# Hybrid decoder step, feed-forward part: the four weight sums of each Strassen pair move from VectorE to GpSimd, in the order first, third, second, fourth

### What is the reference?

```python
D_MODEL = 2048
D_FF = 4 * D_MODEL

def hybrid_layer(x, ...):
    ...
    x = x + jnp.einsum('btc,cd->btd', mix, w_out)
    hf = jnp.einsum('btd,df->btf', rms_norm(x, g_ffn), w_up)
    x = x + jnp.einsum('btf,fd->btd', jnp.square(jax.nn.relu(hf)), w_down)
    return x, k, v, logf, new_buf, h_T
```

### Which lines change?

GpSimd gets a loop over the chunks 1 to 15 that makes all four sums of both pairs. The third sum is made ahead of the second, the semaphore count that ScalarE waits for follows that order, and VectorE's calls of the four sums are gone. The waits ahead of each sum stay of the same kind.

```diff
             accumulate(0, KD // 2 - 2)
+
+            def add_block(dst, src):
+                pool.tensor_tensor(RB[dst], RB[dst], RB[src], ALU.add).then_inc(f_sum, 1)
+
+            with pool.Fori(1, NC) as c:
+                for j in range(2):
+                    b = BLOCKS[j]
+                    for r in (1, 2):
+                        pool.wait_ge(f_raw[b[r]], load_count(c, 5 * j + 3 - r))
+                    add_block(b[1], b[2])
+                    pool.wait_ge(f_raw[b[0]], load_count(c, 5 * j))
+                    pool.wait_ge(f_sum, 4 * pair_count(c, j) + 1)
+                    add_block(b[2], b[0])
+                    pool.wait_ge(f_lo, op_count(c, PROD * j + 1) + 1)
+                    add_block(b[1], b[0])
+                    pool.wait_ge(f_lo, op_count(c, PROD * j + 3) + 1)
+                    pool.wait_ge(f_sum, 4 * pair_count(c, j) + 3)
+                    add_block(b[3], b[1])
             pool.wait_ge(up_done, UPS * (NC - 1))
...
                 if i < UPS and i % PROD in (1, 2, 4, 5):
-                    act.wait_ge(f_sum, 4 * pair_count(c, i // PROD) + {1: 1, 2: 2, 4: 3, 5: 4}[i % PROD])
+                    act.wait_ge(f_sum, 4 * pair_count(c, i // PROD) + {1: 1, 4: 2, 2: 3, 5: 4}[i % PROD])
...
                 ring_lo(c, g + 3)
-                sum_3(c, j)
...
                 combine(c, j, quarter(j, 0, 1), quarter(j, 1, 0), 2, 3)
-                sum_4(c, j)
                 ring_lo(c, g + 5)
...
                 ring_lo(c, g + 7)
-                if j == 0:
-                    sum_1(c, 1)
                 quarter_lo(c, j, 0)
...
                     ring_lo(c, g + 8)
-                    sum_2(c, 1)
                 quarter_lo(c, j, 1)
...
                     if d == DOWNS - 2:
-                        sum_1(c + 1, 0)
                         ring_lo(c + 1, 0)
                     if d == DOWNS - 1:
                         ring_lo(c + 1, 1)
                     if d == DOWNS - 1:
                         add_rows(c, d, 0)
-                        sum_2(c + 1, 0)
```

More of the change, by code:

```diff
@@ L1587, in quarter_lo @@
                 hidden_lo(c, 2 * j + m, half[s], CF + 2 * CF * (c - 1) + 4 * j + n + 1)
[L1589 to L1612, removed]
             def combine(c, j, dst, src, bank, products_done):
```

### Where does the old version spend its time?

The page is one execution under the profiler, slowest core; times in us unless marked ns, Lnnn a source line. Parts: engine busy times, 40 slices in busy tenths (PEclk is TensorE's granted clock), DMA queues, the critical chain, the costliest instruction groups (busy, mean ns, idle before and its releaser), DMA issues.

```text
span 2355.3 us, 50247 instructions
## 1 busy us (share of the span) xinstructions
PE 2288.4 (97%) x19990; PEld 2218.2 (94%) x19990; DVE 1605.8 (68%) x2034; ACT 853.7 (36%) x1194; POOL 156.8 (7%) x196
## 2 busy tenths in 40 slices
PE   7999999999999999999999999999999999999996
PEld 6999898989888999999999999999999999999985
DVE  7259888988884598666566566566566566566553
ACT  5223443344354333243243243243333233233244
POOL 0011111111104031000000000000000000000012
PEclk8999999999999999999999999999999999999998
DMA  7358999889875342333333343343343343343332
GB/s 242 95 177 255 315 320 315 300 296 317 304 277 197 103 133 65 99 110 97 117 117 87 116 125 82 114 125 89 107 126 95 100 134 96 91 133 100 94 111 82
DMA packets 386828, 368.47 MB, mean 156 GB/s; under 512 B 12243, under 2 KB 350580, under 8 KB 385572
## 3 DMA queue, kind: packets, MB, share of 16 engines
q1 hardware_dynamic: 359684, 295.38, 40.7%
q0 software_dynamic: 18608, 67.64, 8.3%
q10 hardware_dynamic: 8448, 4.20, 0.6%
HBM read 354.22 MB, written 12.94 MB: 156 GB/s over the span
## 4 chain that ended last, share of the span: by engine, by line
PE 69%; DVE 12%; ACT 6%; issue 6%; DMA 4%; DVEq 1%; SPq 1%; POOL 0%; ACTq 0%; POOLq 0%
PE PS L1819 36%; PE PS L1823 18%; ACT WH L1050 4%; PE PS L2227 3%; DMA RAW<-in_w_up 3%; DVE WL L1578 3%; PE PS L2229 3%; PE PS L2228 3%; PE PS L1962 2%; DVE SC L1295 1%; DVE RAW L1606 1%; DVE KR L1293 1%; DVE RAW L1612 1%; DVEq L1635 1%; DVE HF L1617 1%
## 5 line engine op out<-in xcount | busy, mean ns | idle before, releaser
L1050 ACT ACTIVATE WH<-RAW 128x1024 fp32r<-128x1024 f32 x338 | 351.1, 1056 | 789.7 <-PE PS L1823 521.4
L1578 DVE TENSOR_TENSOR WL<-RAW,WH 128x1024 fp32r<-128x1024 f32 x338 | 413.2, 1222 | 139.6 <-ACT WH L1050 137.9
L1819 PE MATMUL PS<-XH,WH 128*128 128x260 f32 x1952 | 409.6, 291 | 16.5 <-DVE XL L1231 6.0
L1819 PE MATMUL PS<-HH,WH 128*128 128x260 f32 x2048 | 413.0, 283 | 3.1 <-DVE HL L1583 3.1
L1823 PE MATMUL PS<-HH,WL 128*128 128x260 f32 x2048 | 412.3, 282 | 0.0
L1819 PE MATMUL PS<-HL,WH 128*128 128x260 f32 x2048 | 411.6, 282 | 0.0
L1823 PE MATMUL PS<-XH,WL 128*128 128x260 f32 x1952 | 394.0, 283 | 0.0
L1819 PE MATMUL PS<-XL,WH 128*128 128x260 f32 x1952 | 394.0, 283 | 0.0
L1681 DVE TENSOR_TENSOR A<-A,PS 128x520 f32<-128x520 f32 x256 | 177.1, 695 | 273.5 <-PE PS L1823 272.7
L1819 PEld LDWEIGHTS PS<-XH,WH 128*128 128x128 f32 x1952 | 301.6, 190 | 33.8 <-issue 21.0
L1819 PEld LDWEIGHTS PS<-HH,WH 128*128 128x128 f32 x2048 | 315.2, 188 | 3.4 <-issue 2.7
(11 more groups left out here) (314 smaller groups left out, 3017.5 us busy)
## 6 DMA issues: line engine op xcount, KB each, us to landing
RAW<-in_w_up SPq DMA_DIRECT2D x158, 512.0 KB, 4.2
KR<-in_cache_k POOLq DMA_DIRECT2D x128, 512.0 KB, 5.1
VR<-in_cache_v SPq DMA_DIRECT2D x128, 512.0 KB, 6.4
RAW<-in_w_down SPq DMA_DIRECT2D x128, 512.0 KB, 4.4
RAW<-in_w_in SPq DMA_DIRECT2D x82, 512.0 KB, 5.5
RAW<-in_w_out SPq DMA_DIRECT2D x32, 512.0 KB, 4.8
xT_spill<-A SPq DMA_DIRECT2D x1, 4160.0 KB, 17.2
VR<-xT_spill SPq DMA_DIRECT2D x16, 260.0 KB, 3.5
```

The costliest lines, as they stand in the source:

```text
L1050: nc.scalar.activation(RING_H[SLOT[i]], RB[b], ACT.Copy).then_inc(f_hi, 1)
L1578: V.tensor_tensor(RING_L[SLOT[i]], RB[op_block(i)], RING_H[SLOT[i]].bitcast(F32), ALU.subtract).then_inc(f_lo, 1)
L1819: mm(dsts[c], wh(k), x[:, k, c * HT:(c + 1) * HT], start=first and n == 0 and x is xh, stop=False)
```

### What were the times without the change?

| | before |
|---|---|
| median of 3 runs | 2356.46 us |
| the profiled execution's own time | 2356.93 us |
| its span | 2355.3 us |
| PE (TensorE matmul) busy | 2288.4 us, 97% |
| DVE (VectorE) busy | 1605.8 us, 68% |
| ACT (ScalarE) busy | 853.7 us, 36% |
| POOL (GpSimd) busy | 156.8 us, 7% |
| WL split L1578, one | 1222 ns, x338 |
| WH split L1050, one | 1056 ns, x338 |

### What was expected?

TensorE is nearly always busy, so only delays of a product cost time: 2.5 us lost per chunk, some 0.2 us perhaps won back, 15 chunks x 2.3 us = 34 us, giving 2390 us, range 2366 to 2418.

### What happened to the run time?

Run time went up by 1.6%.

The changed kernel took 2394.48 us (median of four runs, 2393.42 to 2396.9) against 2355.38 us before (four runs, 2354.01 to 2356.71): 39 us longer, ratio 1.0164, 95% interval 1.0151 to 1.0176. The profiled execution took 2396.9 us, with a span of 2395.3 us.

What follows compares the result with a forecast made beforehand.

Steps and rivals of the forecast that it cites:

- the place: Pair 1 of each chunk: the path through two sums and their splits to product 2 has no slack; WL ready 2.5 us later.
- The first pair's sums: Pair 0 of each chunk: its sums are made during the product with w_down, so it stays on time.
- The smaller wait of before: TensorE's other wait in a chunk: taking VectorE's sums away may win back some 0.2 us of it.
- the additions: GpSimd's sums of a block in pair 1: 2.7 us for the first, 3.2 us for the two behind it; VectorE takes 1.23.
- the earlier load: WL split of product 5 in pair 0 comes about 1.6 us sooner, releasing pair 1's load; first sum ends near 1460.7, as before.
- product 1 of pair 1 is not late: Start of pair 1: the first sum ends as it did on VectorE (1460.7 against 1460.87), so product 1 is on time.
- the third sum stands ahead of the second: Pair 1: second and third sums both end 2 x 3.2 us after the first; WL ready at 1469.4 instead of 1466.9.

### Why the prediction held in its number and not in all its steps

The prediction was 2390 us, in 2366 to 2418; measured were 2394.48 us. It said: in pair 1, the second of the two groups of seven products that a chunk makes, product 2 has no slack, and it will start 2.5 us later in each of 15 chunks, because GpSimd's sums are longer and because the third now stands ahead of the second. The place and the size were right, the second reason was wrong, and two effects were not in it.

**The main cause.** Two of the eight sums of a chunk, the first and second of its second pair, lie on a chain without slack: blocks land, first sum, split into a high part (WH, ScalarE) and a low part (WL, VectorE), second sum, split again, product 2. On GpSimd each takes 2.4 to 2.7 us instead of 1.23. With these two alone on GpSimd and everything else as before, the kernel took 2397.41 us against 2355.76; with these two alone taken back to VectorE, and the pair's third sum behind them, the changed kernel took 2357.30 us, no difference from before (ratio 1.0003, interval 0.9993 to 1.0012).

**Right: the place.** TensorE waited for the WL split only in the second pair, 42.3 us in all instead of 11.5. The first pair's sums, three of them made while TensorE multiplies by w_down, cost nothing. The smaller wait of before, ahead of product 5 of pair 1, went as a whole, 0.38 us where 0.2 us was forecast.

**Right in kind, high in size: the additions.** Forecast were 2.7 us for the first sum and 3.2 us for the next two, from 520-column additions of 1.30 and 2.20 us; they take 2.44 us in the mean of 120. The 2.20 us was no slower rate of GpSimd: in the kernel before, additions of the earlier stretch start while VectorE is in a split, and wait for it. GpSimd's line and VectorE's at one such place of the kernel before:

```profile
825.91 4.52 POOL L690 TENSOR_TENSOR TXF<-TXF 128x520 f32<-128x520 f32 x2 [54.95 <-ACT TXF L1035]
...
825.25 2.29 DVE L1166 TENSOR_TENSOR WL<-RAW,WH 128x2048 fp32r<-128x2048 f32 x1 [0.52 <-ACT WH L717]
```

The first of these two additions took 2.79 us, with 1.63 us of the split left at its start; with VectorE idle such an addition takes 1.28 to 1.31 us. So only the 1.30 us should have been scaled up, to 2.55 us, and the 2.20 us was already a sign that the two engines hold one another. The Trainium skill, "GPSIMD Engine Reference", section "Elementwise — side-by-side cycle accounting", puts GpSimd at 1.96 times VectorE's time for such an addition of 2048 elements; the trace agrees, with 2440 against about 1222 ns, 2.0.

**Half right: the earlier load.** The split of product 5 in pair 0, the first group of products, releases the load of pair 1's blocks. It came 1.57 us sooner after the WH split of product 3 (6.83 us instead of 8.40; forecast 1.6). Counted from the same point the first sum of pair 1 starts only 1.0 us sooner (14.85 us instead of 15.86), since from the release of the load to the sum it took 6.8 instead of 6.2 us.

**Wrong: "product 1 of pair 1 is not late".** TensorE waits for it in every chunk, 1.01 us in the mean. The third sum, running on GpSimd, holds VectorE's split of product 1: 2.44 us instead of 1.22. In one chunk of the trace this was most of the delay, since the first sum itself ended only 0.4 us later than before (17.50 instead of 17.09 us behind the WH split of product 3 in pair 0). That a GpSimd addition delays VectorE was shown alone: one addition of two scratch buffers per chunk, added to the kernel before, made it 2382.81 us instead of 2355.76. There it was a scaling ahead of the split that was held, 2.13 us instead of 0.43.

**Wrong: "the third sum stands ahead of the second" and costs its length.** The second sum could not start sooner than the split of product 1 anyway, and the third ran while ScalarE and VectorE made that split; what it cost was the hold of 1.2 us, not its own 2.4 us. With the order put back, from the first sum to the split of product 2 it took 11.05 us instead of 11.15, as a split was held all the same, the one for product 2. The kernel got slower, 2410.01 us, with more of its time at the lower clock.

**Missing: the clock.** Of the 2.6 us per chunk (90.08 - 87.53), 2.0 are found in the nine undisturbed chunks (mean 89.49 us) and the rest, some 8 us over the 14, comes from five chunks in which the granted clock fell after TensorE's waits of about 1 and 1.8 us (0.79 over 8 us, 54 matmuls instead of 66). The Trainium skill, "TensorE: Matmul & The Clock Gate", section "What's actually happening", says that the clock of the matrix array follows how busy it has been, with two levels, 1.2 and 2.4 GHz; the trace agrees as far as the granted clock of 0.79 and the missing matmuls show a part of the stretch at the lower one.

So a path forecast too long by the third sum was made up for by a held split and a clock not thought of; that the total came within 5 us is in part luck. In one chunk of the changed kernel's trace the way from the first sum's start to the end of the split of product 2 grew from 7.27 to 11.15 us: 1.4 us in the first sum (2.65 us), 1.2 us in the held split, 1.3 us in the second sum (2.51 us). No run of the changed kernel takes the hold out alone. By themselves the two effects cost 1.6 us (with the idle addition) and 2.7 us (with the two sums, drops of the clock included) per chunk, together, and with the load 1.0 us sooner, 2.6 us.

### What carries over to other kernels?

Moving work to an idle engine is worth nothing where the busy engine's queue is not what the next stage waits for: six of the eight sums of a chunk ran on GpSimd in the kernel's unchanged time (2357.30 us). A sum in a chain without slack should stay on the engine that makes it in half the time. Before giving GpSimd an addition, look at what VectorE must do within its length: an instruction of VectorE with both operands in SBUF stood still until the addition was nearly over, and so did all behind it. Two short waits of TensorE were also better here than one long one of nearly the same sum, since the clock dropped more often after the long one.

### What did the runs show of the hardware?

- A VectorE instruction with two SBUF operands that starts during a GpSimd addition of 128x1024 ends only after it: in the changed kernel 60 splits of 1.22 us read as 1.85 to 3.09 us and end 1.08 us after the addition, and a scaling of 0.43 us reads as 2.11 us or more and ends 0.28 us after it. One with an operand in the product banks was not touched (0.41 us). Addition and VectorE instruction need no common data.
- The one that starts later is delayed, whichever engine it is on. GpSimd's additions of 1024 columns took 2.39 to 2.41 us with VectorE idle at their start, and up to 2.69 us when a VectorE instruction with two SBUF operands was under way; one of 520 columns took 2.79 us instead of 1.3 with 1.63 us of a VectorE split still to run.
- The granted clock went with how nearly the same idle time was cut: with waits of 1.01 and 1.81 us (mean) five of 14 chunks were lengthened, at 0.79 over 8 us, with one wait of 2.92 us thirteen of 14, eleven of them at 0.61 to 0.64. This is one trace of each kernel; the means of whole runs agree, 0.985 to 0.989 and 0.975 to 0.985. After waits of 1.21 and 0.54 us, in the kernel before with the idle addition, it stayed at 1.00. The kernel with the longer waits in one piece spread over 20 us from run to run, the changed one over 3.5 us.
